# Attention logits from split queries and keys, as three rounded passes per head

### What does this kernel compute?

```python
# even layer: sliding window (6 heads, window 128), then 6 heads over all past keys
logits = einsum('bnqkgd,bnskd->bnkgqs', qb, kb) * SCALE - slope * dist     # masked, with a sink
s_own  = einsum('bhcd,bhld->bhcl', qc, kown) * SCALE - slope * dist_own     # causal
# odd layer: 12 heads over all past keys, with a forgetting bias
# both layers: 4 heads over 256 memory keys, no mask
p = softmax(logits); o = p @ v
y = concatenate(...) * silu(z); x = x + y @ w_out
```

### What does the change do?

Each tile of queries, keys and memory keys is split once: ScalarE copies it, rounded, into a home of its own in `op_hi` or `op_lo`, and VectorE writes the rest over the tile in place. That gives 14 such splits in the even layer and 16 in the odd one, part of them during the projections of queries and keys, the others behind the value rows. The scratch tiles of the head norms move in the even layer, since their place is now in use. The logits of a pair are three passes over all keys of the tile, alternating between the two heads; with the forgetting bias the first pass goes in two pieces, as the last 128 columns accumulate on the causal mask. The single lines in which `hn_sq`, `hn_rs`, `hn_hi` and `hn_lo` get the index `[L]` are left out.

```diff
-        hn_sq = at("hn_sq", [P, 2, S], OP + 16 * K)
-        hn_rs = at("hn_rs", [P, 2, S], OP + 20 * K)
-        hn_hi = at("hn_hi", [P, 2, S], OP + 24 * K, F32R)
-        hn_lo = at("hn_lo", [P, 2, S], OP + 28 * K, F32R)
+        hn_sq, hn_rs, hn_hi, hn_lo = ([at(f"{n}{L}", [P, 2, S], place + 4 * i * K, dt) for L, place in enumerate((R3, OP + 16 * K))]
+                                      for i, (n, dt) in enumerate((("hn_sq", F32), ("hn_rs", F32), ("hn_hi", F32R), ("hn_lo", F32R))))
...
+        qk_parts_lo = [at("qk_e_lo", [P, 12, S], R1, F32R), at("qk_o_lo", [P, 14, S], R1, F32R)]
+        mk_lo = at("mk_lo", [P, 2, MEM], CST + 9 * K, F32R)
...
+        FIRST_SPLIT = 0
+
+        Part = namedtuple("Part", "kind pair tile")
+        memory_keys = [Part("m", 6 + i, i) for i in range(2)]
+        queries = [[(4 + j - 3 if j >= 3 else j) if j < 6 else 4 + j for j in range(KT)],
+                   [j if j < 6 else 6 + j for j in range(KT)]]
+        keys_e = {0: 3, 3: 7, 4: 8, 5: 9}
+        by_tile = [sorted([Part("q", j, t) for j, t in enumerate(queries[0])] + [Part("k", j, t) for j, t in keys_e.items()],
+                          key=lambda part: part.tile),
+                   [Part("q", j, t) for j, t in enumerate(queries[1])]]
+        DURING = [{1: memory_keys, **{u: by_tile[0][2 * u - 4:2 * u - 2] for u in range(2, 6)}, 6: by_tile[0][8:10]},
+                  {u: by_tile[1][2 * u - 4:2 * u - 2] for u in range(2, 5)}]
+        keys_o = [Part("k", j, 6 + j) for j in range(6)]
+        BEHIND = [[by_tile[0][10:11], by_tile[0][11:12], [], []],
+                  [keys_o[0:2], keys_o[2:4], keys_o[4:5], keys_o[5:6] + by_tile[1][6:8] + memory_keys]]
+        for L in range(2):
+            DURING[L] = {u: [part for part in parts if part.pair >= FIRST_SPLIT] for u, parts in DURING[L].items()}
+            BEHIND[L] = [[part for part in parts if part.pair >= FIRST_SPLIT] for parts in BEHIND[L]]
+        SPLITS = [[part for u in sorted(DURING[L]) for part in DURING[L][u]] + sum(BEHIND[L], []) for L in range(2)]
+
+        def split_operand(L, part):
+
+            qk = LAYERS[L][0]
+            if part.kind == "q":
+                return op_hi[:, part.pair, :], qk[:, part.tile, :], qk_parts_lo[L][:, part.tile, :]
+            if part.kind == "k":
+                home = 2 if L == 0 and part.pair == 0 else part.pair
+                return op_lo[:, home, :], qk[:, part.tile, :], qk_parts_lo[L][:, part.tile, :]
+            return op_lo[:, part.pair, 0:MEM], mkT[:, part.tile, :], mk_lo[:, part.tile, :]
+
+        def split_number(L, part):
+            return L * len(SPLITS[0]) + SPLITS[L].index(part) + 1
+
+        def parts_of_pair(L, j):
+
+            query = [part for part in SPLITS[L] if part.kind == "q" and part.pair == j][0]
+            home = 0 if L == 0 and j < 3 else j
+            keys = [part for part in SPLITS[L] if part.kind != "q" and part.pair == home][0]
+            return query, keys
...
+                def heads_of_parts(parts):
+                    for part in parts:
+                        hi, whole, _ = split_operand(L, part)
+                        act.wait_ge(hn_done, hn_base + part.tile + (1 if part.kind == "m" else 3))
+                        nc.scalar.activation(hi, whole, ACT.Copy).then_inc(part_hi_ready, 1)
...
+                    heads_of_parts(DURING[L].get(u, []))
...
+                def parts_behind(t):
+                    if t == 0:
+                        act.wait_ge(hn_done, seen["hn"])
+                    heads_of_parts(BEHIND[L][t])
+                rows_of_values(a0, vv, slice(0, WIDE), n0 + 3, parts_behind)
...
+                def rests_of_parts(parts):
+                    for part in parts:
+                        hi, whole, lo = split_operand(L, part)
+                        dve.wait_ge(part_hi_ready, split_number(L, part))
+                        v.tensor_tensor(lo, whole, hi.bitcast(F32), ALU.subtract).then_inc(part_split, 1)
...
+                    rests_of_parts(DURING[L].get(u, []))
...
+                for parts in BEHIND[L]:
+                    rests_of_parts(parts)
...
                 def logits(p):
                     first = pairs[p][0]
                     forget = first.bias is not None and first.bias[0] == "forget"
+                    j = p // TT
+                    if j >= FIRST_SPLIT:
+                        query, key = parts_of_pair(L, j)
+                        if first.t == ROW_TILES[0]:
+                            pe.wait_ge(part_split, max(split_number(L, query), split_number(L, key)))
+                        rows = slice(P * first.t, P * first.t + P)
+                        keys = slice(P * first.k0, P * first.k0 + first.keys)
+                        (q_hi, _, q_lo), (k_hi, _, k_lo) = (split_operand(L, part) for part in (query, key))
+                        for n, (q, k) in enumerate(((q_hi, k_hi), (q_hi, k_lo), (q_lo, k_hi))):
+                            own = first.keys - P
+                            for lo, hi in ((0, own), (own, first.keys)) if forget and own and n == 0 else ((0, first.keys),):
+                                for e, job in enumerate(pairs[p]):
+                                    (_, qp), (_, kp) = job.q, job.k
+                                    ins = mm(logit_bank(L, p, e)[:, lo:hi], q[qp:qp + HD2, rows],
+                                             k[kp:kp + HD2, keys][:, lo:hi], start=n == 0 and not forget, stop=n == 2)
+                        ins.then_inc(logit_ready, 1)
+                        return
                     ends = [c for c in range(2 * P, first.keys, 2 * P)] + [first.keys]
                     if forget and first.keys - P not in [0] + ends:
```

More of the change, by code:

```diff
@@ L306, in hybrid_block_then_two_attention_layers @@
         logit_ready = sem("logit_ready")
+        part_hi_ready = sem("logit_operand_hi_by_scalar")
+        part_split = sem("logit_operand_split_by_vector")
         stored = sem("stored")
@@ L852, in _, with rows_of_values @@
             n0, a0, units = plan["v"]
-            def rows_of_values(a, dst, cols, mid):
+            def rows_of_values(a, dst, cols, mid, behind=None):
                 for t in range(TT):
@@ L868, in rows_of_values @@
                         weight_heads(mid)
+                    if behind is not None:
+                        behind(t)
             def heads_of_qk(h):
@@ L990, in head_norm_squares @@
                     act.wait_ge(sq_split, n - 1)
-                nc.scalar.activation(hn_sq[:, n % 2, 0:cols], acc[:, 2 * (a % 2) + half, 0:cols], ACT.Square).then_inc(sq_ready, 1)
+                nc.scalar.activation(hn_sq[L][:, n % 2, 0:cols], acc[:, 2 * (a % 2) + half, 0:cols], ACT.Square).then_inc(sq_ready, 1)
             def head_norm_rsqrt(cols):
@@ L999, in head_norm_rsqrt @@
                         act.wait_ge(hn_done, n - 1)
-                    nc.scalar.activation(hn_rs[:, n % 2, 0:cols], aux[:, n % 2, 0:cols], ACT.Ln, scale=1.0 / HD2,
+                    nc.scalar.activation(hn_rs[L][:, n % 2, 0:cols], aux[:, n % 2, 0:cols], ACT.Ln, scale=1.0 / HD2,
                                          bias=small[:, 14:15]).then_inc(ln_done, 1)
@@ L1003, in head_norm_rsqrt @@
                     act.wait_ge(ln_done, n + 1)
-                    nc.scalar.activation(hn_rs[:, n % 2, 0:cols], hn_rs[:, n % 2, 0:cols], ACT.Exp, scale=-0.5).then_inc(rs_ready, 1)
+                    nc.scalar.activation(hn_rs[L][:, n % 2, 0:cols], hn_rs[L][:, n % 2, 0:cols], ACT.Exp, scale=-0.5).then_inc(rs_ready, 1)
                 seen["hn"] += 2
@@ L1022, in _ @@
                 qk, vv = LAYERS[L]
+                hn_base = seen["hn"]
+                def heads_of_parts(parts):
[3 more added lines that the diff above has]
+                        nc.scalar.activation(hi, whole, ACT.Copy).then_inc(part_hi_ready, 1)
                 _, a0, _ = plan[name + "_mem"]
@@ L1049, in _ @@
                         softplus_of_minus_abs(frow[0:C_HEADS, 0, :], frow[0:C_HEADS, 1, :])
+                if L == 0:
+                    heads_of_parts(DURING[L][units])
                 n0, a0, units = plan[name + "_v"]
@@ L1052, in _ @@
                 head_norm_rsqrt(S)
-                rows_of_values(a0, vv, slice(0, WIDE), n0 + 3)
+                def parts_behind(t):
[3 more added lines that the diff above has]
+                rows_of_values(a0, vv, slice(0, WIDE), n0 + 3, parts_behind)
                 if L:
@@ L1485, in head_norm_split @@
                     dve.wait_ge(ssq_ready, n - 1)
-                step(v.tensor_copy(hn_hi[:, n % 2, 0:cols], hn_sq[:, n % 2, 0:cols]))
-                v.tensor_tensor(hn_lo[:, n % 2, 0:cols], hn_sq[:, n % 2, 0:cols], hn_hi[:, n % 2, 0:cols].bitcast(F32),
+                step(v.tensor_copy(hn_hi[L][:, n % 2, 0:cols], hn_sq[L][:, n % 2, 0:cols]))
+                v.tensor_tensor(hn_lo[L][:, n % 2, 0:cols], hn_sq[L][:, n % 2, 0:cols], hn_hi[L][:, n % 2, 0:cols].bitcast(F32),
                                 ALU.subtract).then_inc(sq_split, 1)
```

(10 more changed lines are left out.)

### What does the profiler show before the change?

The page is one execution under the profiler, slowest core; times in us unless marked ns, Lnnn a source line. Parts: engine busy times, 40 slices in busy tenths (PEclk is TensorE's granted clock), DMA queues, the critical chain, the costliest instruction groups (busy, mean ns, idle before and its releaser), DMA issues.

```text
span 1150.5 us, 15505 instructions
## 1 busy us (share of the span) xinstructions
PE 1139.6 (99%) x6114; PEld 945.4 (82%) x6114; DVE 645.6 (56%) x1157; ACT 580.1 (50%) x1008; POOL 139.7 (12%) x153
## 2 busy tenths in 40 slices
PE   7999999999999999999999999999999999999998
PEld 6888888888888888888889888777788888888777
DVE  5584523488746676524548563776345664266631
ACT  5533431234436766633337575777433677377620
POOL 1000000000000000000000004443222000522522
PEclk9999999999999999999999999999999999999999
DMA  5423323223331221332434233212223323122121
GB/s 192 130 74 109 101 83 115 88 95 110 97 106 55 92 92 38 126 110 86 163 135 111 75 108 74 74 38 75 73 73 112 110 74 128 47 84 83 66 74 73
DMA packets 108080, 107.89 MB, mean 94 GB/s; under 512 B 18076, under 2 KB 93212, under 8 KB 108008
## 3 DMA queue, kind: packets, MB, share of 16 engines
q1 hardware_dynamic: 106504, 101.67, 28.8%
q10 hardware_dynamic: 1504, 5.24, 1.2%
HBM read 104.64 MB, written 2.25 MB: 93 GB/s over the span
## 4 chain that ended last, share of the span: by engine, by line
PE 97%; DVE 1%; ACT 1%; DMA 0%; issue 0%; DVEq 0%; ACTq 0%
PE acc L1693 24%; PE acc L1694 24%; PE acc L1695 24%; PE aux L1693 3%; PE acc L2053 3%; PE aux L1695 3%; PE aux L2087 3%; PE aux L1694 3%; PE aux L2075 3%; PE aux L1885 1%; PE aux L1887 1%; PE aux L1886 1%; PE aux L1785 1%; PE aux L1936 1%; PE aux L1935 1%; DMA xrow<-x_dram 0%
## 5 line engine op out<-in xcount | busy, mean ns | idle before, releaser
L1693 PE MATMUL acc<-ht_hi,whi 128*128 128x512 f32 x728 | 284.4, 391 | 1.0 <-DVE ht_lo L1156 1.0
L1695 PE MATMUL acc<-ht_hi,wlo 128*128 128x512 f32 x728 | 283.4, 389 | 0.0
L1694 PE MATMUL acc<-ht_lo,whi 128*128 128x512 f32 x728 | 283.3, 389 | 0.0
L1132 DVE TENSOR_TENSOR wlo<-raw,whi 128x2048 fp32r<-128x2048 f32 x68 | 155.6, 2288 | 106.0 <-ACT whi L727 99.3
L651 POOL TENSOR_SCALAR whi<-raw 128x512 fp32r<-128x512 f32 x68 | 46.4, 682 | 951.9 <-DMA raw<-e_w_in_dram 708.9
L1693 PEld LDWEIGHTS acc<-ht_hi,whi 128*128 128x128 f32 x728 | 136.7, 188 | 29.8 <-issue 1.2
L1695 PEld LDWEIGHTS acc<-ht_hi,wlo 128*128 128x128 f32 x728 | 136.7, 188 | 28.7
L1694 PEld LDWEIGHTS acc<-ht_lo,whi 128*128 128x128 f32 x728 | 136.7, 188 | 27.6
L727 ACT ACTIVATE whi<-raw 128x2048 fp32r<-128x2048 f32 x68 | 129.9, 1911 | 50.6 <-DMA raw<-w_in_dram 22.6
L652 POOL TENSOR_TENSOR wlo<-raw,whi 128x512 fp32r<-128x512 f32 x68 | 89.2, 1312 | 5.7
L1693 PE MATMUL acc<-whi,ht_hi 128*128 128x512 f32 (+1 forms) x224 | 83.9, 375 | 0.0
(11 more groups left out here) (260 smaller groups left out, 1933.5 us busy)
## 6 DMA issues: line engine op xcount, KB each, us to landing
raw<-w_in_dram SPq DMA_DIRECT2D x72, 512.0 KB, 4.6
raw<-o_w_in_dram SPq DMA_DIRECT2D x28, 512.0 KB, 4.7
raw<-e_w_in_dram SPq DMA_DIRECT2D x14, 512.0 KB, 5.2
raw<-w_proj_pool_dram SPq DMA_DIRECT2D x8, 512.0 KB, 4.0
raw<-w_proj_mlstm_dram SPq DMA_DIRECT2D x8, 512.0 KB, 4.0
raw<-w_out_dram SPq DMA_DIRECT2D x8, 512.0 KB, 4.5
raw<-o_w_out_dram SPq DMA_DIRECT2D x8, 512.0 KB, 4.8
raw<-e_w_in_dram SPq DMA_DIRECT2D x14, 256.0 KB, 4.1
```

Source lines behind the costliest of these rows:

```text
L1132: v.tensor_tensor(wlo[:, slot, :], raw[:, slot, :], whi[:, slot, :].bitcast(F32), ALU.subtract).then_inc(w_split, 1)
L1693: mm(out_, w_hi_, x_hi, start=first, stop=False)
L1694: mm(out_, w_hi_, x_lo, start=False, stop=False)
L1695: return mm(out_, w_lo_, x_hi, start=False, stop=last)
```

### How long did it take before?

| what | value |
|---|---|
| time, median of 3 runs | 1151.8 us (1151.51 to 1153.26) |
| the profiled execution | 1152.26 us |
| its span in the trace | 1150.5 us |
| TensorE matmul busy | 1139.6 us, 99% |
| VectorE busy | 645.6 us, 56% |
| ScalarE busy | 580.1 us, 50% |
| GpSimd busy | 139.7 us, 12% |
| chain that ended last | TensorE 97%, VectorE 1%, ScalarE 1% |
| granted TensorE clock | 1.00 of full speed |

### What did the forecast say?

The prediction took TensorE to bound both attentions. From 1151.8 us it took off 7.5 for cheaper logit bursts and added 0.7 for value-row delays and shorter cover, giving 1145 us, between 1141 and 1160.

### Did it help?

Run time stayed within half a per cent, down by 0.25%.

The kernel went from 1152.37 us (median of 8 runs beside it) to 1149.62 us (1148.65 to 1150.68, 8 runs). The ratio is 0.9975, with a 95% interval of 0.9966 to 0.9984: faster by 2.75 us, or 0.24%, where 7 us were forecast.

The account below looks back on a forecast made before the run.

Parts of the forecast that it names:

- 7 us were forecast: Whole kernel: 1151.8 - 7.5 + 0.7 = 1145 us, with chance 0.63 for faster.
- TensorE bounds the attentions, and what it saves arrives: Both attentions: TensorE busy 39.71 and 40.00 of 40 us; its savings reach the end nearly in full.
- The cost before, 38 us for the logits: 32 logit bursts before the change, 18,304 columns per head: about 33 us of columns plus 5 of burst starts.
- Its two terms: Logit bursts before: 1.8 ns a column of the pair, and 0.15 us for each burst.
- A rounded column costs 1.25 to 1.4 ns for the three passes, since the heads overlap: Logits after: 0.47 ns a column per pass, from 256-column matmuls 0.12 us apart; 32 bursts take 28 to 31 us.
- dearer 128-column passes: Logit bursts: 128-column passes cost more than their share, which could eat the whole gain; 0.24 for slower overall.
- 7.5 us out of a range of 7 to 10: Logit bursts: saving of 7 to 10 us, taken as 7.5 since many passes have 128 columns and a weight load.
- The 30 operand splits and the shorter cover cost about 0.7 us: Splits, about half a microsecond each on ScalarE and VectorE, fit idle time; value-row delays and shorter cover add 0.7 us.
- The other side, 1165 us if rounded passes of the two heads do not overlap: Logits: rounded 64-partition passes cost 2.5 ns a column instead of 1.8, some 13 us more; 0.24 for slower overall.

### Why was the prediction wrong in size?

The main cause: a rounded pass costs the longer of its columns and the load of the next stationary operand, and that load takes 0.11 us for 128 columns of queries. A pass is counted here once for the two heads of a pair, which run side by side; a burst is the logit matmuls of one iteration, up to the TensorE instruction behind them (33 bursts in 32 iterations, as the first of the odd layer falls in two). 60 of the 210 passes have only 128 columns and cost about 112 ns, where their columns alone would be 53 at 2.4 GHz. With the logits of half the queries left out, so that the stationary operand has 64 columns and every key column stays, the 128-column passes fell to 58 to 63 ns and the logit bursts from 35.4 to 30.6 us. Of these 4.8 us the short passes gave 3.1; the starts of the 33 bursts gave 1.7, as the load of a burst's first operand is not hidden behind anything. With the 128-column passes of the even layer widened to 192 columns the bursts kept their 35.4 us.

- *TensorE bounds the attentions, and what it saves arrives.* Right. The bursts lost 3.16 us and the attentions 3.12 us.
- *The cost before, 38 us for the logits.* Right in sum: 38.53 us. Its two terms were off in opposite directions: four cycles at 2.4 GHz for each column of the pair give 1.67 ns, not 1.8, and the switch to the heads' half-height matmuls and back costs 0.2 us a burst, not 0.15. These two make 37.2 us; the other 1.3 are not assigned. The switches stay after the change, so 33 bursts keep 6.6 us instead of the 5 reckoned.
- *A rounded column costs 1.25 to 1.4 ns for the three passes, since the heads overlap.* The overlap was right. The rate was the step that failed: it was read from passes of 256 columns, which take 0.12 us, and used for all widths. That 0.12 us was close to a floor. The 54,912 columns of the passes (three times 18,304) take 22.9 us at 2.4 GHz; the bursts' switches take 6.6 us; the short passes 60 x 59 ns, or 3.5 us, more; about 1.5 us are the 6 to 18 ns by which each of the 150 wider passes exceeds its columns, and some 0.4 us is one wait for the values. The sum is 34.9, and 35.4 was measured; the rest is not assigned. The prediction named dearer 128-column passes as a way in which the gain could go, but allowed for them only by taking 7.5 us out of a range of 7 to 10. It reckoned with some 30.5 us of bursts after the change, 4.9 less than measured; 3.5 us for short passes and 1.6 us for switches make up that gap.
- *The first forgetting pass in two pieces* was in the diff but not priced. With it in one piece the bursts lost 1.35 us and the kernel took 1148.27 us instead of 1149.62. These pieces are among the 60 short passes.
- *The 30 operand splits and the shorter cover cost about 0.7 us.* Too much: neither stretch of projections got longer by 0.02 us. A split takes ScalarE half a microsecond, as reckoned (14.5 us for 30), and VectorE about twice that (30.3 us for 30), in time that it had idle.
- *The other side, 1165 us if rounded passes of the two heads do not overlap.* It did not come. With one head's passes left out the kernel took 1149.54 us against 1149.62, so the second head costs nothing that these runs can show.

The Trainium skill, "TensorE: Matmul & The Clock Gate", section "LDWEIGHTS (loading the stationary operand)", gives the load as the number of columns over 1.2 in ns, whatever the rows, which is an estimate of 107 ns for 128 columns and 53 for 64. The trace agrees for the rounded operands: 107 to 112 ns between short passes with 128 columns, 58 to 63 with 64. That the rows do not matter no run here shows, as all loads of the logits have 64 rows. For bf16 the measurement differs and decides: the matmuls of the causal mask start 56 ns apart, each with a load of 128 columns of its own.

### What carries over to other kernels?

Before replacing one dear pass by three cheap ones, count the passes by width and charge each the longer of its columns and the load of the next stationary operand, which is here 0.11 us for 128 float32r columns: 128, 192 and 256 moving columns cost nearly the same (0.11, 0.11 and 0.12 us). A float32 matmul is two records at about two cycles a column (0.216 us a record for 256 columns), so even its 128 columns (0.11 us a record) about cover the load. Three rounded passes therefore gain where they are wide (1.064 to 0.902 us for a burst over 256 keys) and lose over 128 columns (three times 0.11 us against two times 0.11). Keep passes whole: a piece cut off for a mask costs 0.05 to 0.11 us each time.

One way stays open. Two of the three passes (hi x hi and hi x lo) have the same rounded queries as their stationary operand, yet each of the 420 matmuls of the logits has a load of its own in the trace, 420 in all. Whether a load can be spared there, or the keys made the stationary operand, no run tried.

### What did the runs show of the hardware?

- Matmuls on the two halves of the rows start out of the program's order. With the program holding three passes of one head and then three of the other, the trace has two first passes 10 ns apart, then two second ones. Alternating the heads in the program is worth 1.1 us in the bursts (35.37 against 36.45 us), nearly all of it at the forgetting pairs, where without it the two heads' starts drift 56 to 119 ns apart by the last pass. The kernel's medians, 1149.62 and 1150.5 us, go the same way, but the intervals of their ratios overlap.
- The kernel before had full overlap too, although its two float32 records of a head stand in a row in the program: its starts come in pairs 7 ns apart, 215 to 219 ns from pair to pair over 256 columns.
- A bf16 load of 128 columns takes at most about half of a float32r one: the causal mask matmuls (bf16, 128 moving columns, each with its load) start 56 ns apart, the rounded ones 107 to 112.
- Going from matmuls of 128 rows to those of 64 and back costs about 0.1 us each way. With 64 stationary columns instead of 128 the first of the two costs fell to about 0.05 us, so it is mostly the load of the first operand, which nothing hides; the second stayed at 0.09 to 0.10 us. Narrowing the mask matmuls to 64 stationary columns made the step into them 0.09 us longer.
